# A hybrid RG-LRU and attention decoder trunk on eight cores: constants after the first FFN, weight loads issued after the first X blocks, epsilon inside the X rows, post-norm sums on VectorE, the last block in halves

## The chip, the cores and the metric

The kernel runs on all eight cores of one Trainium2 chip. Each core computes one sequence of the batch, with its own copy of the weights in fp32, and no core talks to another. The metric is the device time in microseconds of the slowest core; a profile shows one execution, on its slowest core.

## What is computed

Two layers, each made of a half-step SwiGLU FFN, a mixer and a second half-step FFN, each between two RMS norms and with a residual. The mixer of the first layer is a recurrent block (RG-LRU), that of the second a sliding-window attention.

```python
D_MODEL = 1024; BATCH = 8; SEQ = 4096; DEPTH = 2; D_FF = 2816; RMS_EPS = 1e-6

def rms_norm(x, g):
    y = x * lax.rsqrt(jnp.mean(x * x, axis=-1, keepdims=True) + RMS_EPS)
    return y * g

def swiglu(x, w_gate, w_up, w_down):
    return (jax.nn.silu(x @ w_gate) * (x @ w_up)) @ w_down

for layer in range(DEPTH):
    f = swiglu(rms_norm(h, norm_ffn[layer, 0, 0]), ...)
    h = h + 0.5 * rms_norm(f, norm_ffn[layer, 0, 1])
    hn = rms_norm(h, norm_mix[layer, 0])
    m = rglru_mixer(hn, ...) if layer % 2 == 0 else swa_sink_attention(hn, ...)
    h = h + rms_norm(m, norm_mix[layer, 1])
    f = swiglu(rms_norm(h, norm_ffn[layer, 1, 0]), ...)
    h = h + 0.5 * rms_norm(f, norm_ffn[layer, 1, 1])
```

## The kernel before

A core's 4096 rows are cut into 8 tiles of 512 rows, and each tile into 4 blocks (b0 to b3) of 128 rows. Tiles are worked in four pairs, and the two tiles of a pair are two streams (0 and 1) that go through the six stages ffn0, lru, ffn1, ffn2, attn and ffn3 a little apart, so that TensorE has matmuls of one while the other is in a norm. X holds a tile (`X[i]`, three buffers), XN its normed and transposed bf16 form, HY the normed rows before the transpose, BIG the FFN's hidden rows (22 chunks), FB the FFN's output, NS the small sums and scales of the norms, SG the SiLU results, RB seven buffers for rows of norm gains, and W eight slots for weight pieces of 128x2048 bf16 (16 matmuls of 512 columns each in the first half of an FFN).

A norm before a stage (`norm_in`) is, for each block: ScalarE squares the X rows with a running sum (L428), GpSimd adds epsilon (L389) and raises to the power -1/2 (L391), VectorE scales the rows into HY (L432), TensorE transposes (L456) and ScalarE copies to XN (L462); from the third tile pair on, most of these transposes are DMAs of SyncE's queue instead. The norm behind an FFN is, for each block: ScalarE squares each half of the output from PSUM with a running sum (L602), VectorE multiplies by the gain into FB (L607), GpSimd adds the two halves' sums (L385) and takes the power (L391), and VectorE adds the scaled rows to X (`residual`, L488). In the last stage each block of X is then stored to `out` by one DMA.

The FFN weights, 512 KB as bf16 and 1 MB as the fp32 in HBM, are loaded by GpSimd's DMA queue with a cast (L1093). Some pieces are stored once to a bf16 scratch `wscr` (L1105, on SyncE's queue) and reloaded from there (L1085, SyncE's queue). X, gain rows and outputs also go through SyncE's queue (L331), and each queue takes its DMAs in order: one that waits holds all behind it. A slot of W is refilled when its last reader is done, and, where it was stored, when the store has landed. The first eight loads have no reader to wait for and are held back by `G.gate`: the first by the X load of block b2 of tile 0, the others by the last GpSimd operation of the first norm.

The order on each engine comes from a list scheduler that runs twice (`emit`): first over all operations with costs of its own for each, then with the weight loads inserted. At each step it takes, within a window of 10 operations on ScalarE and VectorE, 4 on GpSimd and 16 on SyncE, the one that can start first; among those within 0.05 us of each other the smallest `rem` wins. So an operation that is removed or made cheaper on paper moves others in the whole program. Constants of the mixers (NSINK, CL) are computed behind the first X load by two small ScalarE activations (exp and ln) and four VectorE operations.

## Time and profile before

| | |
|---|---|
| median of the three executions | 4567.15 us (4565.64, 4567.15, 5442.91) |
| the profiled execution | 4565.9 us; span of its slowest core 4564.9 us |
| spans of the eight cores | 4550.1 to 4564.9 us |
| granted TensorE clock, each core | 0.995 to 0.997 |
| TensorE (PE) busy | 4471.9 us, 98% of the span, 21952 matmuls |
| VectorE / ScalarE / GpSimd busy | 45% / 42% / 17% |
| DMA | mean 181 GB/s; busy share 0.9 in the first third, 0.4 to 0.7 later |
| chain that ended last | PE 86% of the span, DMA 3%, issue 3%, VectorE 3%, GpSimd 2%, ScalarE 2% |

One row of a timeline is an instruction or several of a kind in a row: its start in us from the span's start, how long, the engine, the line, the operation and its tiles, the count, and in brackets how long the engine had been idle before it and what released it. SPq is SyncE issuing a DMA; a DMA issue of GpSimd carries POOL and L1093. An engine that idles costs time only where TensorE comes to wait for it.

### The profile page before, as it was taken

Reading aid. Unit: us, or ns where it says so; the run is one execution under the profiler, and the core shown is the slowest. Engines: PE = TensorE matmul, PEld = TensorE weight load, DVE = VectorE, ACT = ScalarE, POOL = GpSimd, SP = SyncE. Lnnn points to the kernel's source line nnn. Section 1 sums busy time; section 2 is a strip of 40 time slices with the busy share of each in tenths; the row PEclk is TensorE's granted clock in tenths of the full one; section 3 lists DMA queues with packets and bytes.
Section 4 is the critical chain, followed back from the end, with each engine's and each line's share of the span. In section 5 each row is a group of like instructions: output and inputs, shape, how many; then the busy total and the mean of one; then the engine's idle time right before and its main releaser. Section 6 shows DMA issues by size and latency. Waiting matters only on the chain.

```text
span 4564.9 us, 70906 instructions; the slowest of 8 cores (4550.1 to 4564.9 us)
## 1 busy us (share of the span) xinstructions
PE 4471.9 (98%) x21952; PEld 2032.5 (45%) x21952; DVE 2074.5 (45%) x3764; ACT 1927.9 (42%) x3857; POOL 775.6 (17%) x1247
## 2 busy tenths in 40 slices
PE   7999999999999999999999999999999999999999
PEld 3444444444444444444444444444444444444444
DVE  2366323663235542367323654246622456326572
ACT  2456323563235642367223553235622556225451
POOL 2231222222211121111111102112011120111110
PEclk9999999999999999999999999999999999999999
DMA  9998999889986965747765455556665544555654
GB/s 192 177 196 171 184 184 195 179 191 211 198 212 195 216 202 169 202 138 188 233 194 161 143 166 175 167 163 176 179 223 190 158 157 156 172 168 153 179 171 140
DMA packets 339550, 824.29 MB, mean 181 GB/s; under 512 B 143728, under 2 KB 143984, under 8 KB 339184
## 3 DMA queue, kind: packets, MB, share of 16 engines
q1 hardware_dynamic: 289792, 640.95, 43.7%
q0 software_dynamic: 49392, 178.80, 25.1%
q8 instruction: 187, 3.06, 0.3%
q14 instruction: 179, 1.47, 0.1%
HBM read 871.02 MB, written 98.04 MB: 212 GB/s over the span
## 4 chain that ended last, share of the span: by engine, by line
PE 86%; DMA 3%; issue 3%; DVE 3%; POOL 2%; ACT 2%; SPq 0%; POOLq 0%; DVEq 0%; ACTq 0%
PE psall L338 85%; POOL NS L391 1%; DMA W<-wgu 1%; PE psall L456 1%; POOL NS L389 1%; DVE X L488 1%; DMA X<-x 1%; DMA W<-wscr 0%; DMA W<-wdn 0%; ACT JK L525 0%; DMA wscr<-W 0%; PE psall L883 0%; ACT L834 0%; DVE HY L432 0%; DVE FB L522 0%
## 5 line engine op out<-in xcount | busy, mean ns | idle before, releaser
L338 PE MATMUL psall<-XN,W 128*128 128x512 bf16 x12864 | 2834.2, 380 | 22.8 <-ACT XN L462 8.4
L338 PEld LDWEIGHTS psall<-XN,W 128*128 128x128 bf16 x12864 | 1249.7, 98 | 1544.4 <-issue 79.5
L338 PE MATMUL psall<-W,BIG 128*128 128x512 bf16 x5632 | 1232.1, 379 | 3.6 <-ACT JK L602 1.9
L573 DVE TENSOR_TENSOR BIG<-SG,psall 128x512 bf16<-128x512 bf16 x704 | 479.7, 685 | 1157.8 <-PE psall L338 1116.6
L571 ACT ACTIVATE SG<-psall 128x512 bf16<-128x512 f32 x704 | 415.7, 596 | 1223.0 <-PE psall L338 1096.7
L338 PEld LDWEIGHTS psall<-W,BIG 128*128 128x128 bf16 x5632 | 549.0, 98 | 658.9 <-issue 6.1
L607 DVE TENSOR_TENSOR FB<-psall,RB 128x512 f32<-128x512 f32 x256 | 175.5, 690 | 688.8 <-PE psall L338 340.3
L602 ACT ACTIVATE JK<-psall 128x512 bf16<-128x512 f32 x256 | 152.5, 596 | 769.7 <-PE psall L338 751.7
L391 POOL TENSOR_TENSOR NS<-NS,NHALF 128x1 f32<-128x1 f32 x384 | 341.3, 891 | 52.8 <-POOL NS L389 12.6
L432 DVE SCALAR_TENSOR_TENSOR HY<-X,NS,RB 128x1024 bf16<-128x1024 f32 x192 | 245.9, 1284 | 114.0 <-POOL NS L391 112.3
L389 POOL TENSOR_SCALAR NS<-NS 128x1 f32<-128x1 f32 x256 | 110.0, 430 | 972.7 <-ACT JK L525 870.6
L488 DVE SCALAR_TENSOR_TENSOR X<-FB,NS,X 128x1024 f32<-128x1024 f32 x192 | 246.3, 1283 | 55.5 <-POOL NS L391 51.3
L338 PE MATMUL psall<-W,HY 128*128 128x512 bf16 x1024 | 237.6, 382 | 9.2 <-DVE HY L730 9.2
L611 POOL TENSOR_SCALAR NS<-NS 128x1 f32<-128x1 f32 x128 | 37.5, 293 | 1224.1 <-ACT JK L602 1222.8
L1093 POOL DMA_DIRECT2D W<-wgu x209 | 114.8, 550 | 674.7 <-PE psall L338 614.3
L428 ACT ACTIVATE JK<-X 128x1024 bf16<-128x1024 f32 x192 | 202.5, 1055 | 57.5 <-DVE X L488 18.3
L571 ACT ACT_TABLE_LOAD x122 | 156.5, 1283 | 9.2 <-PE psall L338 5.7
L338 PEld LDWEIGHTS psall<-W,HY 128*128 128x128 bf16 x1024 | 97.6, 98 | 137.1 <-issue 27.6
L385 POOL TENSOR_TENSOR NS<-NS 128x1 f32<-128x1 f32 x128 | 98.6, 771 | 297.8 <-DVE FB L607 291.9
L525 ACT ACTIVATE JK<-FB 128x1024 bf16<-128x1024 f32 x64 | 67.6, 1056 | 191.2 <-DVE FB L522 188.8
L462 ACT ACTIVATE XN<-psall 128x1024 bf16<-128x1024 bf16 x112 | 112.8, 1021 | 68.9 <-PE psall L456 68.8
L670 DVE SCALAR_TENSOR_TENSOR BIG<-BIG,PV 128x512 f32<-128x512 f32 x192 | 130.6, 746 | 0.0
(90 smaller groups left out, 2454.4 us busy)
## 6 DMA issues: line engine op xcount, KB each, us to landing
W<-wscr SPq DMA_DIRECT2D x877, 512.0 KB, 4.0
W<-wgu POOLq DMA_DIRECT2D x209, 512.0 KB, 9.6
wscr<-W SPq DMA_DIRECT2D x153, 512.0 KB, 8.8
W<-wdn POOLq DMA_DIRECT2D x87, 512.0 KB, 8.8
RB<-rows SPq DMA_DIRECT2D x56, 512.0 KB, 7.3
W<-wmix POOLq DMA_DIRECT2D x43, 512.0 KB, 8.3
X<-x SPq DMA_DIRECT2D x32, 512.0 KB, 7.8
out<-X SPq DMA_DIRECT2D x32, 512.0 KB, 6.5
```

The source lines that it names most:

```text
L338: ins = e.matmul(out() if callable(out) else out, lhsT=lhs() if callable(lhs) else lhs, rhs=rhs() if callable(rhs) else rhs, start=st, sto ...
L389: pool(s, lambda e: e.tensor_scalar(out=NS[s][:, i:i + 1], in0=NS[s][:, i:i + 1], scalar1=add, scalar2=None, op0=ALU.add), [("NS", s, i)], ...
L391: pool(s, lambda e: e.tensor_tensor(out=NS[s][:, o:o + 1], in0=NS[s][:, i:i + 1], in1=NHALF[:, :], op=ALU.pow), [("NS", s, i), "NHALF"], [ ...
L428: act(s, lambda e: e.activation(out=JK[s][:, :], in_=X[xb][:, b, :], func=AF.Square, scale=1.0 / 32, accum_out=NS[s][:, 16 + b:17 + b]), [ ...
L432: dve(s, lambda e: e.scalar_tensor_tensor(out=HY[s][:, b, :, :], in0=X[xb][:, b, :].rearrange("p (c q) -> p c q", c=NCH), scalar=NS[s][:, ...
L488: dve(s, lambda e: e.scalar_tensor_tensor(out=X[xb][:, b, :].rearrange("p (h t) -> p h t", h=2), in0=FB[s][:, c:c + d + 1:d, :], scalar=R, ...
L571: act(s, lambda e, g=g, hg=hg: e.activation(out=SG[s][:, g, :], in_=PS[hg.bank], func=AF.Silu), [hg], [("SG", s, g)], tab=("silu",), ps=[hg])
L573: dve(s, lambda e, g=g, j=j, hu=hu: e.tensor_tensor(out=A[:, j, :], in0=SG[s][:, g, :], in1=PS[hu.bank], op=ALU.mult), [("SG", s, g), hu], ...
L602: act(s, lambda e, b=b, h=h, h2=h2: e.activation(out=JK[s][:, 0:512], in_=PS[h.bank], func=AF.Square, scale=1.0 / 16, accum_out=NS[s][:, h ...
L607: dve(s, lambda e, c=c, h=h, h2=h2: e.tensor_tensor(out=FB[s][:, c, :], in0=PS[h.bank], in1=GR[:, h2 * 512:(h2 + 1) * 512], op=ALU.mult), ...
L670: dve(s, lambda e, kk=kk, cc=cc, c=c: e.scalar_tensor_tensor(out=XBv[:, cc, :], in0=PREv[:, cc, kk:kk + T], scalar=PV[:, CW + kk * 8 + c:C ...
L1093: return e.dma_start(out=W[:, p.slot, 0:ncols], in_=ap[:, 0:ncols])
```

## The change

- The four constants' operations leave the start and stand behind the first FFN of tile 0 (`derived`), after its chunk 21.
- A one-column SiLU activation at the very start has ScalarE load the table that the FFN needs; before, the first table load stood ahead of the first square.
- The first eight weight loads: pieces 0 and 1 are held by the X load of block b0, pieces 2 and 3 by that of b1, pieces 4 to 7 by the last GpSimd operation of the first norm.
- Each X row gets four more columns that hold 32 times the root of epsilon; the square before a stage runs over 1025 columns, which puts epsilon into its sum, and GpSimd's add (L389) falls away there. It stays behind the mixers.
- The sum of the two halves behind an FFN (L385) goes from GpSimd to VectorE.
- For the last tile, the FFN's gain products and sums take `rem` -1, that is they go ahead of what could start at the same time; and the residual and the store of its last block are made in two halves of 512 columns.

```diff
@@ constants of the kernel, tiles
+PAD = 4
-        X = [sb(f"X{i}", [128, 4, D], F32) for i in range(NX)]
+        X = [sb(f"X{i}", [128, 4, D + PAD], F32) for i in range(NX)]
@@ before the first norm
+        for i in range(NX):
+            dve(P, lambda e, i=i: e.memset(X[i][:, :, D:D + PAD], 32.0 * EPS ** 0.5), [], ["XEPS"], n=16)
+        act(P, lambda e: e.activation(out=CL[:, 0:1], in_=NHALF[:, :], func=AF.Silu), ["NHALF"], ["CL"], n=1,
+            ps_in=False, tab=("silu",))
@@ def rsqrt(s, o, i, add, rem=None)
-                pool(s, lambda e: e.tensor_tensor(out=NS[s][:, i:i + 1], in0=NS[s][:, i:i + 1],
+                dve(s, lambda e: e.tensor_tensor(out=NS[s][:, i:i + 1], in0=NS[s][:, i:i + 1],
...
-            else:
+            elif add is not None:
@@ def norm_a
-            act(s, lambda e: e.activation(out=JK[s][:, :], in_=X[xb][:, b, :], func=AF.Square, scale=1.0 / 32,
+            act(s, lambda e: e.activation(out=JK[s][:, 0:D + 1], in_=X[xb][:, b, 0:D + 1], func=AF.Square, scale=1.0 / 32,
...
-            rsqrt(s, 20 + b, 16 + b, EPS)
+            rsqrt(s, 20 + b, 16 + b, None)
@@ def residual
+            parts = ((0, 1), (1, 2)) if final and k + 1 == ntiles and b == 3 else ((0, 2),)
+            for lo, hi in parts:
...
+                    [("FB", s, x) for x in cs] + [("NS", s, 12 + b), ("X", xb, b)], [xk], n=512 * (hi - lo), ptr=1)
@@ def ffn
-            if len(G.gate) == 1:
+            if len(G.gate) == 2:
                 G.gate.append([o for o in G.ops if o.eng == "pool"][-1])
+                first = -1.0 if final and k + 1 == ntiles else None
...
-                        rsqrt(s, 12 + b, 4 + b, 8 + b)
+                        rsqrt(s, 12 + b, 4 + b, 8 + b, first)
@@ the loads of the first X blocks, and the stages
-                if (s, b) == (0, 2):
+                if s == 0 and b < 2:
                     G.gate.append(o)
...
                         ffn(s, k, si, int(st[3]), final)
+                        if (k, si) == (0, 0):
+                            derived()
@@ def plan_weights
-        held = [gate[i > 0]] if p.prev is None else [max(p.prev.ops, key=lambda x: pos[id(x)]), p.prev.load] + p.prev.keep
+        held = [gate[min(i // 2, 2)]] if p.prev is None else [max(p.prev.ops, key=lambda x: pos[id(x)]), p.prev.load] + p.prev.keep
```

The numbers of lines shift: what is L338, L391, L432, L456, L488, L607 and L1093 before is L339, L396, L437, L461, L498, L619 and L1110 after; the sum L385 becomes L390, the add L389 becomes L394.

Place one is GpSimd's queue in the first norm of tile 0. `xl0_0` to `xl0_2` are the semaphores of the X loads of blocks b0 to b2. First the kernel before, then the changed one:

```order
L389 TENSOR_SCALAR NS<-NS 128x1 [waits s_act]
L391 TENSOR_TENSOR NS<-NS,NHALF 128x1 [waits s_pool,s_dve]
L389 TENSOR_SCALAR NS<-NS 128x1 [waits s_act]
L1093 DMA W<-wgu 128x2048 [waits xl0_2]
L391 TENSOR_TENSOR NS<-NS,NHALF 128x1 [waits s_pool]
L389 TENSOR_SCALAR NS<-NS 128x1 [waits s_act]
L391 TENSOR_TENSOR NS<-NS,NHALF 128x1 [waits s_pool]
L389 TENSOR_SCALAR NS<-NS 128x1 [waits s_act]
L391 TENSOR_TENSOR NS<-NS,NHALF 128x1 [waits s_pool]
L1093 DMA W<-wgu 128x2048 [waits s_pool]
L1093 DMA W<-wgu 128x2048 x6
```

```order
L1110 DMA W<-wgu 128x2048 [waits xl0_0]
L1110 DMA W<-wgu 128x2048
L396 TENSOR_TENSOR NS<-NS,NHALF 128x1 [waits s_act,s_dve]
L1110 DMA W<-wgu 128x2048 [waits xl0_1]
L1110 DMA W<-wgu 128x2048
L396 TENSOR_TENSOR NS<-NS,NHALF 128x1 [waits s_act] x3
L1110 DMA W<-wgu 128x2048 [waits s_pool]
L1110 DMA W<-wgu 128x2048 x3
```

Four weight loads now stand ahead of the second power, two of them right behind the landing of b0, and the four adds are gone.

Place two is GpSimd's queue between the second half of ffn1 and the first norm of ffn2, stream 0, first pair. `ws6`, `ws0`, `ws5` and `ws7` are stores to the scratch out of slots 6, 0, 5 and 7 of W. L391 and L396 that wait on `s_dve` or stand right behind L385 are powers of the norm behind ffn1, those behind L389 or on `s_act` alone are powers of the norm before ffn2. Before, then after:

```order
L1093 DMA W<-wgu 128x2048 [waits s_pe,w4,ws4]
L385 TENSOR_TENSOR NS<-NS 128x1 [waits s_act,s_pool,s_dve]
L1093 DMA W<-wgu 128x2048 [waits s_pe,w6,ws6]
L391 TENSOR_TENSOR NS<-NS,NHALF 128x1 [waits s_pool]
L385 TENSOR_TENSOR NS<-NS 128x1 [waits s_act,s_dve]
L391 TENSOR_TENSOR NS<-NS,NHALF 128x1 [waits s_pool]
L385 TENSOR_TENSOR NS<-NS 128x1 [waits s_act,s_dve]
L391 TENSOR_TENSOR NS<-NS,NHALF 128x1 [waits s_pool]
L385 TENSOR_TENSOR NS<-NS 128x1 [waits s_act,s_dve]
L389 TENSOR_SCALAR NS<-NS 128x1 [waits s_act]
L391 TENSOR_TENSOR NS<-NS,NHALF 128x1 [waits s_pool]
L1093 DMA W<-wgu 128x2048 [waits s_pe,w0,ws0]
```

```order
L1110 DMA W<-wgu 128x2048 [waits s_pe,w1]
L624 TENSOR_SCALAR NS<-NS 128x1 [waits s_act] x4
L396 TENSOR_TENSOR NS<-NS,NHALF 128x1 [waits s_dve] x3
L1110 DMA W<-wgu 128x2048 [waits s_pe,w5,ws5]
L396 TENSOR_TENSOR NS<-NS,NHALF 128x1 [waits s_act]
L396 TENSOR_TENSOR NS<-NS,NHALF 128x1 [waits s_dve]
L396 TENSOR_TENSOR NS<-NS,NHALF 128x1 [waits s_act] x2
L1110 DMA W<-wgu 128x2048 [waits s_pe,w0,ws0]
L1110 DMA W<-wgu 128x2048 [waits w7,ws7]
L1110 DMA W<-wgu 128x2048 [waits s_pe,wr4]
L1110 DMA W<-wgu 128x2048 [waits s_pe,w1]
L396 TENSOR_TENSOR NS<-NS,NHALF 128x1 [waits s_act]
```

The load that waits for `ws6` stood ahead of the first power; now three powers run before the first load that waits for a store. The power of the last block stands behind four loads, of which two wait for stores.

Place three is SyncE's queue where the X tile of the second pair's stream 0 (buffer X2) is loaded, while the first pair's stream 0 is in ffn3 and its stream 1 in attention. Before, then after:

```order
L331 DMA RB1<-rows 128x1024 [waits rb1,s_dve]
L331 DMA X2<-x 128x1024 [waits s_dve]
L1105 DMA wscr<-W 128x2048 [waits w1]
L331 DMA RB2<-rows 128x1024 [waits rb2,s_dve]
L331 DMA X2<-x 128x1024 [waits s_dve]
L1105 DMA wscr<-W 128x2048 [waits w4]
L331 DMA X2<-x 128x1024 [waits s_dve]
L1105 DMA wscr<-W 128x2048 [waits w4]
L331 DMA X2<-x 128x1024 [waits s_dve]
```

```order
L332 DMA RB1<-rows 128x1024 [waits rb1,s_dve]
L332 DMA X2<-x 128x1024 [waits s_dve]
L332 DMA RB2<-rows 128x1024 [waits rb2,s_dve]
L332 DMA X2<-x 128x1024 [waits s_dve]
L1122 DMA wscr<-W 128x2048 [waits w0]
L332 DMA X2<-x 128x1024 [waits s_dve]
L1122 DMA wscr<-W 128x2048 [waits w6]
L1122 DMA wscr<-W 128x2048 [waits w3]
L1122 DMA wscr<-W 128x2048 [waits w5]
L332 DMA X2<-x 128x1024 [waits s_dve]
```

A store that waits for a weight load stood between the X loads of b0 and b1; now b1's follows b0's with only a load of gain rows between, and stores stand behind it.

## Rows read from the trace of the kernel before

**Rows 1.** Windows: stretch, its length, busy us by engine, PEclk, DMA share, GB/s.
```profile
0.00:90.00 90.00, 66.44 (x326) 30.67 (x327) 22.00 (x36) 29.13 (x44) 23.66 (x46) 1.00 0.94 196
90.00:1400.00 1310.00, 1276.33 (x6372) 585.47 (x6371) 569.74 (x1022) 558.54 (x1072) 297.70 (x513) 0.99 0.93 191
1400.00:4540.00 3140.00, 3113.34 (x15185) 1409.44 (x15184) 1475.00 (x2699) 1337.43 (x2733) 448.32 (x680) 1.00 0.59 176
```

**Rows 2.** PE's waits: line, releaser: us in total, times, longest one.
```profile
PE psall L456 <- DVE HY L432: 27.7, 24, 11.1
...
PE psall L338 <- DMA W<-wgu: 4.8, 6, 1.2
```

**Rows 3.** Timeline of the start: start us, us, engine, instruction [idle before <-releaser].
```profile
5.74 1.28 ACT L428 ACT_TABLE_LOAD   x1 [5.74 <-DMA X<-x]
...
11.87 1.06 ACT L428 ACTIVATE JK<-X 128x1024 bf16<-128x1024 f32 x1 [0.64 <-DMA X<-x]
12.35 0.78 POOL L1093 DMA_DIRECT2D W<-wgu  x1 [0.74 <-DMA X<-x]
...
17.93 3.80 POOL L1093 DMA_DIRECT2D W<-wgu  x7 [0.55 <-POOL NS L391]
...
21.29 24.02 PE L338 MATMUL psall<-XN,W 128*128 128x512 bf16 x97 [1.37 <-ACT XN L462]
```

**Rows 4.** Windows around the first weight loads (columns as in rows 1).
```profile
10.00:12.00 2.00, 0.94 (x8) 0.77 (x8) 0.80 (x1) 1.28 (x3) 0.22 (x1) 1.00 1.00 285
12.00:22.00 10.00, 3.81 (x27) 2.60 (x27) 4.17 (x7) 6.23 (x10) 8.34 (x13) 1.00 0.55 105
```

**Rows 5.** Timeline of PE, 40 to 90 us.
```profile
64.24 0.61 PE L456 MATMUL psall<-IDENT,HY 128*128 128x128 bf16 x8 [0.92 <-DVE HY L432]
...
85.40 45.05 PE L338 MATMUL psall<-XN,W 128*128 128x512 bf16 x208 [1.16 <-DMA W<-wgu]
```

**Rows 6.** Timeline of the end.
```profile
4552.40 0.19 POOL L385 TENSOR_TENSOR NS<-NS 128x1 f32<-128x1 f32 x1 [13.19 <-DVE FB L607]
...
4558.24 1.24 POOL L385 TENSOR_TENSOR NS<-NS 128x1 f32<-128x1 f32 x1 [0.20 <-DVE FB L607]
4559.62 0.55 POOL L391 TENSOR_TENSOR NS<-NS,NHALF 128x1 f32<-128x1 f32 x1
4560.27 1.28 DVE L488 SCALAR_TENSOR_TENSOR X<-FB,NS,X 128x1024 f32<-128x1024 f32 x1 [0.84 <-POOL NS L391]
```

**Rows 7.** Timeline, 500 to 520 us (second FFN to third FFN).
```profile
501.15 0.57 POOL L1093 DMA_DIRECT2D W<-wgu  x1 [3.12 <-DMA wscr<-W]
...
513.67 1.01 PE L456 MATMUL psall<-IDENT,HY 128*128 128x128 bf16 x8 [3.80 <-DVE HY L432]
...
514.48 3.62 PE L338 MATMUL psall<-XN,W 128*128 128x512 bf16 x8
```

**Rows 8.** Groups of instructions: out<-in xcount | busy, mean ns of one | idle before.
```profile
L462 ACT ACTIVATE XN<-psall 128x1024 bf16<-128x1024 bf16 x112 | 112.8, 1021 | 68.9 <-PE psall L456 68.8
```

**Rows 9.** X tiles, 0 to 75 us: time from a DMA's issue to its landing.
```profile
DMA to landing us min/median/max: 4.6/10.0/22.1
```

**Rows 10.** Timeline, 296 to 352 us (first recurrent stage).
```profile
305.88 1.28 DVE L488 SCALAR_TENSOR_TENSOR X<-FB,NS,X 128x1024 f32<-128x1024 f32 x1 [0.77 <-POOL NS L391]
...
307.08 0.21 DVE L727 COPY HST<-FB 128x1 f32<-128x1 f32 x2
...
308.75 5.28 PE L338 MATMUL psall<-W,HY 128*128 128x512 bf16 x12 [8.63 <-DVE HY L730]
...
346.97 2.52 PE L338 MATMUL psall<-SG,W 128*128 128x512 bf16 x8 [3.02 <-DVE SG L679]
```

**Rows 11.** Timeline, 936 to 950 us (first attention stage).
```profile
944.03 1.06 ACT L428 ACTIVATE JK<-X 128x1024 bf16<-128x1024 f32 x1 [11.13 <-DMA X<-x]
...
945.89 0.61 PE L338 MATMUL psall<-BIG 64*128 64x256 bf16 x4 [4.83 <-ACT BIG L789]
```

**Rows 12.** Timeline, SyncE's queue, 905 to 948 us.
```profile
926.16 0.72 SPq L331 DMA_DIRECT2D X<-x  x1
```

63 lines of the change are left out of this document (34 added, 29 removed).

## The prediction

> **What bounds the kernel now.** I read the page first: PE is busy 98% of the span on 21952 matmuls that the change leaves as they are. So the change can only move what PE waits. The windows by stage say where that is: 90.0 - 66.4 = 23.6 us in the first 90, 1310.0 - 1276.3 = 33.7 us up to 1400, and 3140.0 - 3113.3 = 26.7 us in the long rest [rows 1]; of the page's 4564.9 - 4471.9 = 93.0 the last 9 lie around and behind the last matmuls. The granted clock is 0.99 to 1.00 in them, so it gives little back. The list of PE's waits names the releasers: VectorE's scaling before the transposes, 27.7 us in 24 waits, of which one of 11.1 is the start, and weight loads 4.8 us in 6 waits [rows 2]. Everything to win is in these 93 us, 2% of the span, and in a dozen places. I took the timeline at the start, at the end and at each wait above 3 us, and looked in the order of the changed kernel at what stands there.
>
> **The start, term 1.** Before, the first block's square waits for the table load at 5.74 (1.28 us), the square of b2 for its X block at 11.87, the first weight load goes out at 12.35 and the other seven from 17.93, and the first real matmul starts at 21.29 [rows 3]. The DMA engines are full at 10 to 12 us and 0.55 busy at 12 to 22 [rows 4]: 4.5 us of DMA time lie idle there. PE then waits for weights, last at 85.40, 4.8 us in all [rows 2, 5]. With the loads issued from about 5.8 us (b0 lands by 5.74) the weight transfers come up to 4.5 us earlier.
>
> What it costs: pieces 0 and 1 now share the DMA engines with the X blocks b1 to b3. Those were in by about 12.8 (full share until 12, a falling one after; b2's square ends at 13.1 [rows 3, 4]). From about 7.5, when the first bytes of piece 0 can move, they have some 5.0 us of DMA time left. If both queues get the same share, b3 lands at 7.5 + 2 x 5.0 = 17.5. Behind its landing come the square 1.06 [rows 3], the power 0.55 and a pass of VectorE over 1024 columns 1.28 [rows 6], eight transposes 1.01 [rows 7], the copy to XN 1.02 [rows 8] and about 1.1 for the sum's read-out and five hops: 6.0 us, so PE starts at 23.5, 2.2 later. That X blocks do slow down beside weights is in the trace: alone the first takes 4.6 us from issue to landing, beside weight loads up to 22.1 [rows 9]. The bounds: no slowdown, and the chain without adds, DMA issue and constants between starts PE at about 19.7 (-1.6); at one share in three the X blocks need 15 us, and PE starts at 28.0 (+6.7).
>
> The end of this stage is the later of two chains. By DMA it comes 4.5 us earlier. By PE it moves by the later start less the waits that vanish, 4.8 for weights and 0.92 for stream 1's first transpose [rows 5], whose power now stands ahead of the weight load: 2.2 - 5.7 = -3.5. I take **-3.5**, range -4.5 to +1.0. The table load and the constants save nothing by themselves: b3's landing is behind them.
>
> The Trainium skill, DMA: Bandwidth & Descriptors, section on queues, rings and completion order, says that each DMA engine takes turns between its queues a packet at a time. So loads that are issued behind X blocks still take turns with them: this rule speaks against the change. With turns of like length it gives the 2.2 that I take, with a weight turn twice as long +6.7 and +1.0 for the stage. Rows 9 agree with the sharing, and don't tell the share.
>
> **Terms 2 to 5, waits that the new order touches.**
> 2. At 308.75 PE waits 8.63 us for L730 of the recurrent stage. VectorE works off four residuals before it, the last after 0.77 of idling [rows 10] (L488). In the changed order three stand ahead of it. That takes out 1.28 + 0.77, and puts some 0.15 of sums in (two copies of one column take 0.21 [rows 10]): **-1.9**, range -2.1 to 0.
> 3. At 346.97 PE waits 3.02 us for SG of stream 1 [rows 10]. The changed order has 16 matmuls instead of 8 between the last transpose and this place: 8 x 0.217 (45.05 / 208 [rows 5]) of the wait are filled. **-1.7**, range -1.7 to 0.
> 4. At 513.67 PE waits 3.80 us for HY, and the next 8 matmuls take 3.62 [rows 7], where 8 x 0.217 and the tail of the last would be 1.9, so they run at half the pace: 5.5 us in all. The chain is late because a weight load that waits 3.12 us for a store stands in GpSimd's queue ahead of the first power, at 501.15 [rows 7]; in the changed order three powers run before such a load, and the adds are gone. But the transposes are placed 8 matmuls (1.7 us) earlier. **-4.0**, range -5.5 to 0.
> 5. At 945.89 PE waits 4.83 us because ScalarE sat 11.13 us on an X block [rows 11], whose load went out only at 926.16 [rows 12], in the queue behind a store that waits for a weight load. In the changed order no store stands between b0's load and b1's. The X block then lands in time unless its gain rows hold it. **-4.8**, range -4.9 to 0.
>
> **Term 6, the shorter norm.** Without L389, and with L385 off GpSimd, a norm's chain is 0.4 us shorter for a block, and up to 1.2 for the last, where the sum sat out VectorE's residual: L385 takes 0.19 us alone and 1.24 beside it [rows 6]. The scheduler however uses all of this to put the transposes 8 matmuls earlier in 12 places. Small waits for HY (12.8 us outside the start and 513.67 [rows 2, 7]) so stay about as they are: **0**, range -5 to +5. The cover is the other stream's matmuls. The 128 sums cost VectorE about 0.1 to 0.15 us each, 19 us at most, beside PE; the wider square and the memsets cost under 0.1.
>
> The Trainium skill, SBUF — State Buffer, section on who interferes with whom, says that a GpSimd operation reading SBUF is blocked for the whole of a VectorE operation with two SBUF inputs. The two durations of L385 agree. By that rule the power stays exposed, and what leaves is only the add's turn, no more than in term 6.
>
> **Term 7, the constants.** They now stand behind chunk 21 of tile 0's FFN: one table load there, where ScalarE waits for PE, and one back before the next SiLU, in the turn from ffn0 to the recurrent stage, where transposes wait on ScalarE. A load is 1.28 [rows 3]. **+0.5**, range 0 to 1.3.
>
> **Term 8, the end.** From the residual of b2 (ended 4559.43) to that of b3 lie 0.84 us with the add (1.24, blocked) and the power (0.55) [rows 6]. Without the add -0.3. Four sums on VectorE, which is the bound here, +0.4; two half residuals of about 0.75 for one of 1.28, +0.2; the last store moves half the bytes, about -0.6. **-0.3**, range -1.5 to +0.5.
>
> **Term 9, waits that are new.** The order changes in all engines over the whole program; weights, stores and reloads stand in other places in three in-order queues. The trace of before has five waits of 3 to 9 us between 300 and 1400 that come from just such places; I remove or shorten four and can't expect that none comes in. One of the size of 513.67 with its slow matmuls: **+5.5**, range 0 to +15.
>
> **The sum.** -3.5 - 1.9 - 1.7 - 4.0 - 4.8 + 0 + 0.5 - 0.3 + 5.5 = -10.2. The profiled execution took 4565.9 us: 4555.7. The median of the runs is 1.25 above it: **4557 us**.
>
> **Rivals.**
> A. Forecast: -3 to -22 us, centre 4557. For it: terms 2 to 5 rest on named rows and the printed order.
> B. The waits move and don't shrink: what is won at 308, 347, 513 and 945 comes back elsewhere, since the planner knows neither blocked powers nor late stores. The start's -3.5 and little else stays: 4564, between 4561 and 4567. Against it: the places found have less ahead of them, and I saw no new wait of that kind except the next.
> C. Slower: the power of b3 in the turn at 501 us stands behind four loads, two of which wait for stores. That a late DMA can hold an engine 11.13 us is seen elsewhere [rows 11]. If the power is held until such a store lands, stream 0's fourth transpose is late by as much less about 4 us of cover; with 16 us it costs 12 and the slow matmuls 1.7, in place of term 4's -4.0 and term 9's 5.5: -10.2 + 4.0 - 5.5 + 13.7 = +2.0, 4569. It decides from a hold of about 14 us on. Against it: a store held GpSimd 3.12 us there before [rows 7].
> D. The early loads do nothing (they only share with X): term 1 is 0, 4560.5, inside A.
>
> **Chances.** A with D 0.66, B 0.24, C 0.10. Range 4545 to 4569: below it lie cases in which nearly all terms reach their good ends and no wait comes in (under 1 in 10), above it C beyond its threshold (under 1 in 10). What a measurement of this kernel tells from no change is about 2%, 91 us. PE's whole idle time is 93 us, so faster by 2% would need all of it: 0.01. Slower by 2% would need nine waits of 10 us more: 0.01. Within: 0.98.
>
> **What would show it.** In the profile after: W loads issued from 5.8 us and DMA share near 1 from 8 to 22; first matmul of L339 at 20 to 28 and hardly any weight waits up to 90, the wait-free stretch beginning at 80 to 84; the wait before L743's reader under 7; no HY wait of 3 us near 500; no ScalarE idling on X<-x near 930. Wrong would make it: a first matmul behind 28, a GpSimd load waiting over 5 us for `wscr` ahead of a power, or PE idle before 1400 above 60 us.

## The result, and the profile after

The kernel after takes 4547.4 us, the kernel before 4565.7 (medians of 16 runs each, measured together). The ratio is 0.9951, interval 0.9935 to 0.9967: 15 to 30 us less, centre 22. The forecast was 4557, 9 us less, so the direction was right, the time lies inside the stated range (4545 to 4569), and the size was half of what came. The profiled execution of the kernel after took 4544.4 us; its slowest core is core 3, with a span of 4543.4.

For differences of a few us the text below uses the **mean core span**: the time from a core's first to its last instruction, averaged over cores and executions. In some executions the cores of one die (four of the eight), or two cores of it, run at a lower clock whatever the kernel: the mean core span leaves out that die, the ratio leaves out the executions in which a die is over 1% longer by it, and the medians count all. The ± is one standard error, with the cores taken as independent. The runs were made on several chips, and the mean core span of the kernel before is 4556 to 4564 us on them; so each run is set against executions of the kernel before on its own chip, and only then against another run.

TensorE's waits in the kernel after, core 3 (line, releaser: us in total, times, longest one), to be set beside [rows 2]:

```profile
PE psall L461 <- DVE HY L437: 22.8, 11, 10.2
PE psall L339 <- DVE HY L743: 8.1, 1, 8.1
PE psall L339 <- ACT XN L467: 7.1, 3, 2.9
PE psall L339 <- DMA W<-wdn: 5.8, 2, 4.8
PE psall L339 <- DMA W<-wscr: 5.8, 3, 3.1
...
PE psall L339 <- DMA W<-wgu: 1.4, 1, 1.4
```

The waits for HY fell from 27.7 us in 24 to 22.8 in 11. Of the 22.8, 10.2 is the start. So 13 small waits are gone, and that is the main thing that the prediction did not see. Averaged over the eight cores they fell from 25.1 waits to 11.3, but only from 25.7 us to 23.2: between 105 and 2051 us 7.6 us of small waits for HY left, and behind that waits for HY grew from 2.8 to 5.8 us. The weight loads of wgu make one wait in place of six; a load of wdn makes a new one of 4.8. Averaged over the eight cores, all waits of TensorE together fell from 80.7 to 63.7 us.

Windows of the same core, to be set beside [rows 1] (stretch, length, busy us by engine, granted clock, DMA share, GB/s):

```profile
0.00:90.00 90.00, 69.45 (x351) 33.28 (x352) 22.45 (x36) 28.62 (x44) 18.41 (x39) 1.00 1.00 206
90.00:1400.00 1310.00, 1290.15 (x6479) 593.68 (x6478) 587.41 (x1091) 580.49 (x1100) 243.47 (x421) 0.99 0.93 196
```

TensorE idles 20.6 us in the first 90 (23.6 before) and 19.9 up to 1400 (33.7 before). The start, the tail and three of the places that the prediction named (start us, us, engine, instruction [idle before <- releaser]):

```profile
6.58 1.31 POOL L1110 DMA_DIRECT2D W<-wgu  x2 [3.71 <-DMA X<-x]
16.16 1.06 ACT L433 ACTIVATE JK<-X 128x1025 bf16<-128x1025 f32 x1 [1.98 <-DMA X<-x]
21.91 8.37 PE L339 MATMUL psall<-XN,W 128*128 128x512 bf16 x31 [1.37 <-ACT XN L467]
...
302.06 4.15 PE L339 MATMUL psall<-W,HY 128*128 128x512 bf16 x12 [8.09 <-DVE HY L743]
...
336.63 1.89 PE L339 MATMUL psall<-SG,W 128*128 128x512 bf16 x8 [0.95 <-DVE SG L692]
...
486.91 9.89 PE L339 MATMUL psall<-W,BIG 128*128 128x512 bf16 x32 [4.76 <-DMA W<-wdn]
...
503.54 0.61 PE L461 MATMUL psall<-IDENT,HY 128*128 128x128 bf16 x8
...
4537.67 0.16 DVE L390 TENSOR_TENSOR NS<-NS 128x1 f32<-128x1 f32 x1
4539.57 1.42 DVE L498 SCALAR_TENSOR_TENSOR X<-FB,NS,X 128x512 f32<-128x512 f32 x2 [0.51 <-POOL NS L396]
```

The first weight loads go out at 6.58 and block b3 lands at 16.2, so the first real matmul starts at 21.91. The wait behind the recurrent stage's last operation is nearly as long as before (8.09 for 8.63 [rows 10]). The next one shrank from 3.02 to 0.95, the stall at 514 [rows 7] is gone, and 4.76 us at 487 are new.

**Where the time went.** TensorE issues the same 21952 matmuls in both kernels, so the start of the n-th matmul can be compared between the two traces. The table gives after less before, the median over the eight cores, and how it changes in each stretch:

| stretch, us of before | difference at its end | change | of it |
|---|---|---|---|
| 0 to 105 | -4.6 | -4.6 | start |
| 105 to 390 | -11.3 | -6.7 | -1.1 at 309, -4.6 around 347, -1.0 small waits |
| 390 to 495 | -8.6 | +2.7 | the new wait for wdn |
| 495 to 540 | -12.5 | -3.9 | the stall at 514 |
| 540 to 891 | -16.1 | -3.6 | small waits, most of them for HY |
| 891 to 967 | -22.2 | -6.1 | the stall at 946 |
| 967 to 2051 | -30.0 | -7.8 | seven small waits for HY (3.2 us of idling), waits for `wscr` (2.0 to 0.7) and what is not idle time; -6.3 of it at 1455 to 1660 |
| 2051 to the end | -22.2 | +7.8 | new waits, 4.9 of it at 2,900 to 3,300 |

The idling that a wait shows is less than what it costs: at the place shown under "How epsilon does it" the eight transposes of a block wait 0.35 us and come 0.51 later (1.82 for 1.31). That is a part of the 3.4 us by which the change from 967 to 2051 is larger than the fall of all waits there (7.8 to 3.4 us); the rest was not traced.

### The profile page after: what moved, and what is told of

Its sections match the earlier page's. It is cut to its first block, busy times and chain, and to the rows that moved or that the text cites. A ratio compares the mean times of both kernels' runs of the same rounds, so it can differ in the third digit from the quotient of the medians.

```text
span 4543.4 us, 70237 instructions; the slowest of 8 cores (4522.4 to 4543.4 us)
## 1 busy us (share of the span) xinstructions
PE 4462.7 (98%) x21952; PEld 2031.4 (45%) x21952; DVE 2079.1 (46%) x3896; ACT 1927.7 (42%) x3859; POOL 586.5 (13%) x926
## 3 DMA queue, kind: packets, MB, share of 16 engines
q0 software_dynamic: 49248, 177.76, 25.1%
## 4 chain that ended last, share of the span: by engine, by line
PE 88%; DMA 4%; DVE 2%; issue 2%; ACT 2%; POOL 1%; SPq 1%; DVEq 0%; ACTq 0%; POOLq 0%
PE psall L339 86%; DMA W<-wgu 2%; DMA W<-wdn 1%; PE psall L461 1%; DMA W<-wscr 1%; POOL NS L396 1%; DVE X L498 0%; SPq L453 0%; DMA wscr<-W 0%; ACT L847 0%; PE psall L896 0%; DMA FB<-BIG 0%; ACT SG L847 0%; DVE HY L437 0%; ACT JK L536 0%
## 5 line engine op out<-in xcount | busy, mean ns | idle before, releaser
L339 PE MATMUL psall<-XN,W 128*128 128x512 bf16 x12864 | 2826.9, 380 | 18.8 <-ACT XN L467 7.1
L339 PEld LDWEIGHTS psall<-XN,W 128*128 128x128 bf16 x12864 | 1247.9, 98 | 1532.5 <-issue 63.5
L339 PE MATMUL psall<-W,BIG 128*128 128x512 bf16 x5632 | 1235.4, 380 | 12.4 <-DMA W<-wdn 5.8
L339 PEld LDWEIGHTS psall<-W,BIG 128*128 128x128 bf16 x5632 | 549.6, 98 | 671.8 <-issue 21.5
L619 DVE TENSOR_TENSOR FB<-psall,RB 128x512 f32<-128x512 f32 x256 | 175.6, 689 | 726.3 <-PE psall L339 364.4
L396 POOL TENSOR_TENSOR NS<-NS,NHALF 128x1 f32<-128x1 f32 x384 | 329.3, 867 | 572.2 <-DVE NS L390 411.8
L498 DVE SCALAR_TENSOR_TENSOR X<-FB,NS,X 128x1024 f32<-128x1024 f32 (+1 forms) x193 | 245.9, 1275 | 43.4 <-POOL NS L396 41.5
L437 DVE SCALAR_TENSOR_TENSOR HY<-X,NS,RB 128x1024 bf16<-128x1024 f32 x192 | 241.0, 1280 | 51.4 <-POOL NS L396 50.8
L339 PE MATMUL psall<-W,HY 128*128 128x512 bf16 x1024 | 237.3, 382 | 8.3 <-DVE HY L743 8.1
L433 ACT ACTIVATE JK<-X 128x1025 bf16<-128x1025 f32 x192 | 203.6, 1060 | 86.9 <-DVE X L498 53.4
L1110 POOL DMA_DIRECT2D W<-wgu x210 | 114.5, 546 | 709.2 <-PE psall L339 631.6
L624 POOL TENSOR_SCALAR NS<-NS 128x1 f32<-128x1 f32 x128 | 35.2, 276 | 1254.9 <-ACT JK L614 1254.5
L339 PEld LDWEIGHTS psall<-W,HY 128*128 128x128 bf16 x1024 | 97.6, 98 | 136.3 <-issue 26.9
L394 POOL TENSOR_SCALAR NS<-NS 128x1 f32<-128x1 f32 x64 | 35.4, 553 | 916.2 <-ACT JK L536 915.9
L831 DVE COPY_PREDICATED psall<-UPPER,psall 128x256 f32<-128x256 uint16 x248 | 97.4, 420 | 66.2 <-PE psall L339 66.0
## 6 DMA issues: line engine op xcount, KB each, us to landing
W<-wgu POOLq DMA_DIRECT2D x210, 512.0 KB, 11.7
```

The lines of the kernel that those rows point to most:

```text
L339: ins = e.matmul(out() if callable(out) else out, lhsT=lhs() if callable(lhs) else lhs, rhs=rhs() if callable(rhs) else rhs, start=st, sto ...
L396: pool(s, lambda e: e.tensor_tensor(out=NS[s][:, o:o + 1], in0=NS[s][:, i:i + 1], in1=NHALF[:, :], op=ALU.pow), [("NS", s, i), "NHALF"], [ ...
L433: act(s, lambda e: e.activation(out=JK[s][:, 0:D + 1], in_=X[xb][:, b, 0:D + 1], func=AF.Square, scale=1.0 / 32, accum_out=NS[s][:, 16 + b ...
L437: dve(s, lambda e: e.scalar_tensor_tensor(out=HY[s][:, b, :, :], in0=X[xb][:, b, 0:D].rearrange("p (c q) -> p c q", c=NCH), scalar=NS[s][: ...
L498: dve(s, lambda e, xs=xs, cs=cs: e.scalar_tensor_tensor(out=xs.rearrange("p (h t) -> p h t", t=512), in0=FB[s][:, cs[0]:cs[-1] + 1:d, :], ...
L619: dve(s, lambda e, c=c, h=h, h2=h2: e.tensor_tensor(out=FB[s][:, c, :], in0=PS[h.bank], in1=GR[:, h2 * 512:(h2 + 1) * 512], op=ALU.mult), ...
```

## Experiments

Three theories. **Theory 1**: the gain comes from the new order that the planner makes when some operations are gone or cheaper. **Theory 2**: it comes from the shorter norm chain itself, with epsilon out of GpSimd's way and the sums on VectorE, whatever the order. **Theory 3**: the early weight loads bring a part of their own.

### The parts alone

**e1_frozen: the chain without the order.** All engines keep the order of before; the adds of EPS vanish from GpSimd's list and the sums stand on VectorE behind the multiply that feeds them.

```diff
-pool: NS[16+b] += EPS          (before each of 192 input-norm powers)
+Square reads X[.., 0:D+1], whose last column holds 32*sqrt(EPS)
-pool: NS[4+b] += NS[8+b]       (before each FFN's post-norm power)
+dve:  the same, right behind the multiply with GR; every other instruction stays in its place
```

(The edits of e1_frozen and e2_order are given in short form.)

> The kernel before with its order of all instructions kept as it is; only the work itself is changed: epsilon stands in the X rows (no GpSimd add of EPS) and the post-norm sums run on VectorE right behind the gain multiply. Every other instruction stands where it stood. Theory 1 (the gain of the full change comes from the new order that the planner makes, and from the loads at the start): only the waits for a norm shrink, by the 0.2 to 1.2 us of an add each, the order keeps all waits of 3 us and more: -1 to -5 us against before, and no W<-wdn wait at 487. Theory 2 (the gain comes from the shorter norm chain itself, whatever the order): -12 to -18 us, the waits of 308.75, 346.97, 513.67 and 945.89 gone or halved.

Measured: mean core span -14.4 ± 1.9 us against before (24 core spans). But the two long stalls that theory 2 wanted gone stand in its trace (core 1):

```profile
513.64 0.65 PE L468 MATMUL psall<-IDENT,HY 128*128 128x128 bf16 x8 [2.85 <-DVE HY L444]
...
941.54 0.61 PE L340 MATMUL psall<-BIG 64*128 64x256 bf16 x4 [4.52 <-ACT BIG L801]
```

The HY waits went from 25.1 to 9.3 per core, all waits of TensorE from 80.7 to 75.4 us. There is no trace of before on this chip, where its mean core span is 7 us longer than in the trace of before read here, so the two traces can't say where all of the 14.4 lie. So the chain alone is worth more than half of the gain, as theory 2 says, though not at the places it named: what is seen to leave are small waits. The stalls at 514 and 946 belong to the order.

**e2_order: the order without the chain.** The kernel after in its own order, with the adds and sums back on GpSimd, each inside its power's step, and the square over 1024 columns.

```diff
+pool: NS[i] += EPS, or NS[i] += NS[8+b], and a wait for it
 pool: NS[o] = NS[i] ** -0.5
```

> The kernel after, in its own order, but with the adds of EPS and the post-norm sums back on GpSimd, each ahead of its power, and Square over 1024 columns as before. Theory 1 (the order and the start): -13 to -20 us against before, so within 5 us of the kernel after. Theory 2 (the shorter chain): it loses most of the gain, -7 to +3 us against before, -5 of it from the early weight loads at the start.

Measured: -3.8 ± 0.9 (ratio 0.9991, 0.9977 to 1.0005). Theory 1 falls as it stood. By the start of the same matmul the order had its gain at 514 and at 946 (-4.4 and -3.7), and lost it again: TensorE waits for HY 36.8 times per core, 41.3 us in all, where after has 11.3 times. The new order is tighter, and needs the shorter chain.

**e3_gate: the early loads alone.**

```diff
-if len(G.gate) == 1:
+if len(G.gate) == 2:
...
-if (s, b) == (0, 2): G.gate.append(o)
+if s == 0 and b < 2: G.gate.append(o)
...
-held = [gate[i > 0]]
+held = [gate[min(i // 2, 2)]]
```

> The kernel before with only the gates of the first weight loads changed (two pieces behind X block 0, two behind block 1, the rest behind the first norm's last power). Theory 3 (loads at the start carry a part of their own, by rows about the time that the last weight wait ends earlier, 85.40 to 80.02, less what the epsilon gives): -3.5 to -5 us against before, all of it won before 100 us, and the order of all later work unchanged. Rival (forecast D: first matmul held by the norm either way): 0 to +1 us.

Measured: +2.0 ± 1.1. Theory 3 fails for the edit alone, and the start's timeline (core 3) says why:

```profile
13.22 0.57 POOL L391 TENSOR_TENSOR NS<-NS,NHALF 128x1 f32<-128x1 f32 x1
...
19.18 0.17 DVE L953 TENSOR_SCALAR CL<-PV 128x16 f32<-128x16 f32 x1 [6.19 <-DMA PV<-pvec]
...
23.36 0.17 DVE L943 TENSOR_SCALAR NSINK<-BC 128x16 f32<-128x16 f32 x1 [4.01 <-DMA BC<-bcast]
23.54 2.48 DVE L432 SCALAR_TENSOR_TENSOR HY<-X,NS,RB 128x1024 bf16<-128x1024 f32 x2
24.94 0.78 PEld L456 LDWEIGHTS psall<-IDENT,HY 128*128 128x128 bf16 x8 [11.06 <-issue]
...
28.55 2.72 PE L338 MATMUL psall<-XN,W 128*128 128x512 bf16 x6 [1.37 <-ACT XN L462]
```

The small tables of constants, PV and BC, are issued beside the early weights and land at 19.2 and 23.3; before, on the same core, BC landed at 14.0. The constants derived from them stand in VectorE's queue ahead of the norm's multiplies, though the scale of b2 was ready at 13.8. TensorE's weight loads idle 11 us, and the first L338 matmul starts at 28.55.

**e4_const: the constants alone,** moved behind the first FFN as in the full change, with the Silu table loaded at the start.

> The kernel before with only the constants moved behind the first FFN and the Silu table loaded at the start. The planner makes its order anew with these few instructions in another place. If the moved work is all that counts: -0.5 to +1 us, term 7 of the prediction. If any new order moves the waits (the gain of the full change is then partly the luck of an order): a difference of over 3 us to either side after 100 us, made up of single waits that are in one of the two traces alone.

Measured: +0.7 ± 0.9 (ratio 0.9998, 0.9984 to 1.0011). Worth nothing alone, and the small new order that it brings costs nothing that can be measured.

### Which part of the chain

A turn is the eight transposes of one block. Epsilon and the sums were not measured apart in the kernel before as it is: e7_eps and e8_sums gave no time, nor did the repeats e5_before and e6_after. From here on the kernels turn all blocks on TensorE: TURN, which sends the turns of tiles 4 to 7 to DMA, is set behind the last tile. Up to about 2,220 us the order is word for word that of before.

```diff
-TURN = (2, 0)
+TURN = (99, 0)
```

**n0_before: the base.**

> The kernel before with one number changed: TURN is (99, 0), so that the blocks of tiles 4 to 7 are turned on TensorE like those of tiles 0 to 3, and none by DMA. The order up to about 2,220 us is that of the kernel before, word for word. It is the base of the three kernels beside it, which have the same number. Both theories: up to 2,200 us its waits are those of before (8.6 near 309, 3.0 near 347, 3.8 near 514, 4.8 near 946, each within 1.5 us); behind it TensorE has 112 blocks of 1.0 us and the turns of attention more to do, so +80 to +160 us in all.

Measured: +37.5 ± 1.1 against before (ratio 1.0080). Less than the 80 to 160 expected. There are 80 more blocks to turn, not 112, and 64 smaller turns of attention. And a block's eight transposes take 1.01 us only beside an idle TensorE; in a full stream they move the next matmul by 0.45 us, as the rows further down show, 36 us for the 80.

**n2_eps: epsilon alone, in the base's order.**

> The base in its own order, with epsilon in the X rows alone (no GpSimd add ahead of the 256 input-norm powers); the post-norm sums stay on GpSimd. Both parts together gave -14 us by the mean core span. If the waits of TensorE for HY (the input norm, 27.7 us in 24) are the place of the gain: -7 to -11 us against the base up to 2,200 us. If the gain is the sums' (the last norm of an FFN, whose add waits on GpSimd behind VectorE's work): -2 to -5 us.

Measured: -26.4 ± 1.1 against n0_before, of which -12 up to 2,050 us by the start of the same matmul (median of the cores) and the rest in the half where TensorE has more blocks to turn. The adds that fall away are 192; the text above counts the 64 behind the mixers with them, and these stay. The HY waits per core went from 33.3 to 5.8, which is 11.6 us of idling; all waits of TensorE fell from 67.2 to 49.9. The other 9 us of the gain are no idle time: 7 of them are busy time of TensorE, and a turn's row is up to 1.01 us behind an idle TensorE and 0.61 in a full stream. TensorE, core 1, n0_before and then n2_eps:

```profile
PE psall L456 <- DVE HY L432: 31.8, 33, 12.0
```

```profile
PE psall L465 <- DVE HY L441: 17.7, 5, 11.6
```

**n3_sums: the sums alone, in the base's order.**

> The base in its own order, with the post-norm sums alone on VectorE; epsilon is still added on GpSimd. If the gain is the input norm's: -2 to -6 us against the base up to 2,200 us. If it is the sums': -9 to -12 us. If the two parts shorten the same waits, each alone gives over half, and the two sum to more than 18 us.

Measured: +1.6 ± 1.1. The sums are worth nothing by themselves; epsilon carries all of the chain's gain.

**How epsilon does it.** Behind many stages stand four turns, 4 matmuls apart. Here is such a place in the kernel before, core 2, without SyncE and the weight loads of TensorE:

```profile
1455.35 1.28 DVE L488 SCALAR_TENSOR_TENSOR X<-FB,NS,X 128x1024 f32<-128x1024 f32 x1 [0.96 <-POOL NS L391]
...
1455.77 1.30 POOL L391 TENSOR_TENSOR NS<-NS,NHALF 128x1 f32<-128x1 f32 x1 [0.21 <-ACT JK L428]
...
1459.04 0.22 POOL L389 TENSOR_SCALAR NS<-NS 128x1 f32<-128x1 f32 x1
1459.05 1.28 DVE L432 SCALAR_TENSOR_TENSOR HY<-X,NS,RB 128x1024 bf16<-128x1024 f32 x1 [0.53 <-POOL NS L391]
...
1459.47 1.30 POOL L391 TENSOR_TENSOR NS<-NS,NHALF 128x1 f32<-128x1 f32 x1 [0.21 <-POOL NS L389]
...
1460.49 0.61 PE L456 MATMUL psall<-IDENT,HY 128*128 128x128 bf16 x8 [0.20 <-DVE HY L432]
1460.85 0.22 POOL L389 TENSOR_SCALAR NS<-NS 128x1 f32<-128x1 f32 x1
1460.87 1.29 DVE L432 SCALAR_TENSOR_TENSOR HY<-X,NS,RB 128x1024 bf16<-128x1024 f32 x1 [0.53 <-POOL NS L391]
...
1462.30 0.61 PE L456 MATMUL psall<-IDENT,HY 128*128 128x128 bf16 x8 [0.35 <-DVE HY L432]
```

VectorE's multiply of block b and GpSimd's add for block b+1 start together. The power can only start behind the add, 0.42 us after the multiply, and runs 1.30 us in place of 0.57 alone, so it ends 0.44 us behind the multiply. The next multiply needs it and starts 1.82 us after this one (1460.87 - 1459.05). TensorE's own pace is 1.31 us: 4 matmuls at 0.217 and 0.45 for the transposes. The chain is the slower, and TensorE waits 0.2 to 0.35 at each block. The same place in the kernel after, core 2:

```profile
1431.74 2.36 POOL L396 TENSOR_TENSOR NS<-NS,NHALF 128x1 f32<-128x1 f32 x3 [0.21 <-POOL NS L394]
...
1432.41 1.28 DVE L498 SCALAR_TENSOR_TENSOR X<-FB,NS,X 128x1024 f32<-128x1024 f32 x1 [0.96 <-POOL NS L396]
...
1433.61 4.87 DVE L437 SCALAR_TENSOR_TENSOR HY<-X,NS,RB 128x1024 bf16<-128x1024 f32 x4
...
1434.50 0.80 POOL L396 TENSOR_TENSOR NS<-NS,NHALF 128x1 f32<-128x1 f32 x1 [0.39 <-ACT JK L433]
...
1435.80 0.70 POOL L396 TENSOR_TENSOR NS<-NS,NHALF 128x1 f32<-128x1 f32 x1 [0.50 <-ACT JK L433]
...
1437.60 0.61 PE L461 MATMUL psall<-IDENT,HY 128*128 128x128 bf16 x8
1438.04 1.03 PE L339 MATMUL psall<-W,BIG 128*128 128x512 bf16 x4
1438.90 0.61 PE L461 MATMUL psall<-IDENT,HY 128*128 128x128 bf16 x8
```

Four multiplies in 4.87 us, 1.2 apart, for the powers now run one block ahead. The power of b0, the second of the three from 1431.74 on, needs no add; it begins 0.1 us ahead of VectorE's residual (1432.41) and takes 0.54, where before the power of b0 came behind its add, beside the residual, and took 1.30 (1455.77). From then on each power still ends about 0.4 us behind the VectorE operation that it began beside (1435.30, and the first multiply ends at 1434.89), but that is the operation of the block before its own: b2's scale is there at 1435.30, and b2's multiply starts at 1436.0. 1.2 is below 1.31, and TensorE waits for nothing. In n2_eps, with the order of before, four multiplies at the same place take 4.87 us as well, and the turns come 1.31 apart. Over the whole kernel, VectorE's idling ahead of this multiply halves (busy, mean ns | idle before), before (core 7) and after (core 3):

```profile
L432 DVE SCALAR_TENSOR_TENSOR HY<-X,NS,RB 128x1024 bf16<-128x1024 f32 x192 | 245.9, 1284 | 114.0 <-POOL NS L391 112.3 <-POOL NS L389 1.0
```

```profile
L437 DVE SCALAR_TENSOR_TENSOR HY<-X,NS,RB 128x1024 bf16<-128x1024 f32 x192 | 241.0, 1280 | 51.4 <-POOL NS L396 50.8 <-issue 0.4
```

The Trainium skill, SBUF — State Buffer, section on who interferes with whom, says that a VectorE instruction with two SBUF inputs contends with a GpSimd instruction that reads SBUF, and that the ports that they share are an exclusive lock. The trace agrees: the power takes 0.57 alone and 1.30 beside the multiply, and each of those that begin beside one ends 0.41 to 0.44 us behind its end.

**n4_gate_const: the two edits at the start together.**

> The base with the gates of the first weight loads and the constants moved together, and the Silu table loaded at the start; nothing of the norm changed. The gates alone gave no gain, since the constants' operands (BC landed at 23.3 us in place of 15.7) stood ahead of the norm's multiply on VectorE, and the first L339 matmul came at 29 us. Theory 3 (the two edits pay only together): the first L339 matmul at 22 to 25 us, the last weight wait of the start over by 82 us, and -3.5 to -5 us at 100 us against the base. Rival (the loads are bound by the queue's transfers in any case): -1 to +1 us at 100 us. Behind 100 us both: -2 to +2 us more from the new order.

Measured: -1.4 ± 1.1 at the end, -5.2 at 100 us (mean of the six cores that count there; single ones -2 to -10). The first L338 matmul starts at 22.1 us (core 0):

```profile
22.11 6.14 PE L338 MATMUL psall<-XN,W 128*128 128x512 bf16 x18 [1.37 <-ACT XN L464]
```

(The 15.7 us above is when VectorE first used BC in the kernel before; it had landed at 14.0.) Theory 3 holds in this form: with the constants out of the way, BC's late landing holds nobody. Of the gain at 100 us a part was given back by stalls of the new order further on.

### Do the parts add up, and what does an order do?

**n1_after: the full change on the same base.**

> The kernel after with TURN (99, 0), the counterpart of n0_before. Epsilon alone gave -26 us against n0_before by the mean core span, the sums +2, gates and constants -1. If the parts add up and the order brings nothing of its own: -25 to -31 us. If the new order brings a gain of its own: -33 us or more. If the parts overlap: -20 us or less.

Measured: +5.2 ± 0.8 against before, so -32.3 ± 1.4 against n0_before. The parts by themselves sum to -26.4 + 1.6 - 1.4 = -26.2. The order brings -6 ± 2 more, with the changes at the tail, which no run takes apart.

**n8_oldgate: n1_after with the gates of before.** The diff is the one under e3_gate, reversed.

> n1_after with the first weight loads gated as before (one piece behind X block 2, the rest behind the first norm's last power), all orders but GpSimd's loads the same. If the early loads pay once the constants are out of the way: 3 to 5 us later than n1_after at 100 us and at the end. Rival (the loads are bound elsewhere, the start's gain is epsilon's and the constants'): within 1.5 us.

Measured: +2.9 ± 1.1 against n1_after. The waits for weights at the start come back (core 0):

```profile
78.74 3.61 PE L339 MATMUL psall<-XN,W 128*128 128x512 bf16 x16 [1.65 <-DMA W<-wgu]
82.96 9.23 PE L339 MATMUL psall<-XN,W 128*128 128x512 bf16 x42 [0.60 <-DMA W<-wgu]
```

So the early loads are worth about 3 us in the full change and nothing without the moved constants.

**n7_poolsum: n1_after with the sums on GpSimd, planned anew.**

```diff
-dve(s, ... NS[i] += NS[add] ..., n=1, rem=rem)
+pool(s, ... NS[i] += NS[add] ...)
```

> n1_after with the post-norm sums back on GpSimd, planned anew. In the frozen order their place made +1.6 us of difference. If the sums' place means nothing: within 4 us of n1_after. If the sums on VectorE shorten the last norm of each FFN where TensorE waits for it: +5 us or more. If VectorE's share of them costs: -4 us or less.

Measured: +11.7 ± 1.0. In the frozen order the same operations on the same engines made 1.6 the other way, so this is the order's doing: 6.9 of it fall between 880 and 950 us, where this wait stands in its trace (core 0):

```profile
939.13 0.61 PE L339 MATMUL psall<-BIG 64*128 64x256 bf16 x4 [6.69 <-ACT BIG L802]
```

**n9_cost, n10_cost110, n11_cost135, n13_cost160, n14_cost200: one number of the planner.** The instructions are those of n1_after; only the duration with which the planner reckons GpSimd's power differs (0.85 in both kernels), and with it the order.

```diff
-pool(s, ... op=ALU.pow ..., dur=0.85)
+pool(s, ... op=ALU.pow ..., dur=0.6)      (1.1, 1.35, 1.6, 2.0)
```

> n1_after with one number of the planner changed: GpSimd's power is planned with 0.6 us in place of 0.85, as the rows have it (0.55 to 0.60). The instructions are the same, their order is another. It says how far an order alone moves the time. Theory 2 (orders are worth little in sum): within 6 us of n1_after, with other waits at other places. Theory 1: over 8 us to either side.

> n1_after with the power planned at 1.1 us in place of 0.85 (n9_cost had 0.6: +23.5 us against n1_after). The instructions are the same. Slack theory: TensorE's turns stand later behind each norm, the small waits for HY stay few: -6 to +2 us against n1_after. Luck theory: anywhere from -15 to +25, with no course over 0.6, 0.85, 1.1 and 1.35.

> n1_after with the power planned at 1.35 us, which is what the plan of the kernel before has for add and power together. Slack theory: as n10_cost110 or a little better on the small waits, -8 to +2 us against n1_after. Luck theory: over 8 us away from n10_cost110 to either side.

> n1_after with the power planned at 1.6 us. Against the kernel before by mean core span the four so far are +28.7 (0.6), +5.2 (0.85), +8.3 (1.1), -6.6 (1.35). Slack theory: the waits for HY are few already at 1.35, more slack gives nothing more: -10 to 0. If 1.35 was a lucky order: +3 to +12.

> n1_after with the power planned at 2.0 us. Slack theory: -8 to +8 us against before, since turns planned far too late begin to hold the matmuls that read them, with waits for XN in place of HY. If 1.35 was a lucky order: +3 to +15.

Measured, mean core span against before, and TensorE's waits per core:

| planned power, us | against before | HY waits | their us | all waits, us |
|---|---|---|---|---|
| 0.6 | +28.7 ± 1.0 | 28.9 | 32.0 | 64.8 |
| 0.85 | +5.2 ± 0.8 | 8.0 | 17.7 | 44.6 |
| 1.1 | +8.3 ± 0.8 | 9.9 | 20.3 | 47.5 |
| 1.35 | -6.6 ± 0.6 | 5.0 | 16.1 | 38.3 |
| 1.6 | +2.3 ± 0.8 | 5.0 | 16.9 | 51.5 |
| 2.0 | +43.8 ± 1.2 | 8.4 | 39.5 | 80.8 |

A number nearest to the time that the power takes alone gave an order 23.5 us slower than 0.85: the planner put the turns where a blocked power can't have HY ready. With more slack the HY waits go down to five a core, as the slack theory said, and stay there from 1.35 to 1.6. The remaining 9 us between 1.35 and 1.6 are not HY's. In the trace of 1.6 a load of wdn is late for 4.5 to 7.1 us at one matmul on every core, where the longest such wait of 1.35 is 1.0 (core 0 of 1.6):

```profile
PE psall L461 <- DVE HY L437: 17.9, 5, 10.4
PE psall L339 <- DMA W<-wdn: 8.1, 3, 6.3
PE psall L339 <- DVE HY L743: 7.3, 1, 7.3
```

That part is the luck of an order: from 0.85 to 1.6 the HY waits stay few, and the times lie between -6.6 and +8.3 with no course. At 2.0 the turns are planned so late that long waits come back: behind the start's, HY is late by 8.12 us at 307, 4.73 at 2,618 and 5.33 at 3,756 (core 2). n11_cost135 is faster than before although it has the turns on TensorE (ratio 0.9979, 0.9968 to 0.9990). It doesn't beat the kernel after; 1.35 together with the turns by DMA was not run.

**n12_before_cost: slack in the kernel before.** n0_before with the power planned at 1.35 and nothing else; epsilon and sums stay on GpSimd.

> n0_before with the power planned at 1.35 us in place of 0.85; epsilon and sums are added on GpSimd as before, nothing else is changed. Slack theory: the planner's number does for the kernel before what the shorter chain did in the frozen order, -15 to -26 us against n0_before, and the waits for HY fall from 33 to under 12. Chain theory (the time that the add takes is what counts): -3 to +3 us. Luck theory: within 10 us of n0_before to either side, with waits at other places.

Measured: +10.0 ± 0.7 against before, so -27.5 ± 1.2 against n0_before, with 4.8 HY waits per core in place of 33.3. One number in the planner brought what removing 192 adds brought (-26.4); the two differ by less than what the luck of an order moves. At a place like the one shown above the turns now stand 8 matmuls apart and wait for nothing (core 1):

```profile
3699.84 0.61 PE L456 MATMUL psall<-IDENT,HY 128*128 128x128 bf16 x8
3700.29 1.89 PE L338 MATMUL psall<-W,BIG 128*128 128x512 bf16 x8
3702.01 0.61 PE L456 MATMUL psall<-IDENT,HY 128*128 128x128 bf16 x8
```

Turns every 2.17 us leave room for a chain of 1.82. So the chain was slower than the plan allowed for, and either may be changed.

## Why the prediction was right or wrong

| term | forecast | measured | by |
|---|---|---|---|
| 1 start | -3.5 | -4.6 | table of stretches |
| 2 + 3 waits at 309 and 347 | -3.6 | -5.7 (-1.1 and -4.6) | table |
| 4 stall at 514 | -4.0 | -3.9 | table |
| 5 stall at 946 | -4.8 | -6.1 | table |
| 6 shorter norm | 0 | -12.4 | small waits of the table; n2_eps |
| 7 constants | +0.5 | +0.7 ± 0.9 | e4_const |
| 8 end | -0.3 | -0.4 | last matmul to the end of the span, mean of the cores: 9.04 to 8.66 |
| 9 new waits | +5.5 | +10.5 | table |

Terms 1 to 6 and 9 sum to the table's -22.2; term 7 lies inside them, term 8 behind the last matmul. The forecast was -10.2.

**The step that failed is term 6.** It said that the scheduler uses the shorter chain to put the transposes 8 matmuls earlier, so that the small waits stay, and that what leaves is only the add's turn of 0.4 us. It reckoned with the delay of one chain. What counts in a row of four turns is the pace: 1.82 us for each block against TensorE's 1.31. Without the add the pace is 1.2, because each power runs a block ahead and is ready 0.7 us before its multiply starts: 0.6 us less for each block, and with it from above TensorE's pace to below it. The rows for it were there, the powers of 1.30 beside a multiply and HY's 112.3 us of idling on NS, and they were not looked up. The rule of the skill that the prediction quoted there was right; the conclusion that the power "stays exposed" was not, since what the rule delays is now the power of a later block. The -12.4 is what the table leaves for small waits: 6.5 us of it are idling for HY in 12 waits, some more is what such waits cost beyond their idling, and 1.3 are waits for `wscr`, which the shorter chain does not explain.

**Term 9** stood for one new stall of 5.5 us. There came 2.7 us at 487 (a wait of 4.76 on core 3, less on others) and 7.8 behind 2,051. The kind was right and the size half. Its miss of +5.0 hid two fifths of term 6's -12.4; that the total was off by no more than 12 us is so in part luck.

**Term 1** was 1.1 short, and its parts were near: b3 landed at 16.2 (17.5 forecast) and the first matmul started at 21.91 (23.5 forecast), while the last wait-free stretch began at 80.02 (80 to 84 forecast). The prediction's own rows give 18.8 and 28.5 for the two bounds of that start where it has 19.7 and 28.0; its -3.5 doesn't rest on them. Its saying that the constants "save nothing by themselves" is right and missed what they are for: left where they were, they cost the start its gain (e3_gate). Worth of the early loads by themselves in the full change: 2.9 ± 1.1.

**Terms 2 and 3.** The wait at 309 was to shrink by 1.9 and shrank by 0.5; 12 matmuls behind it took 4.15 for 5.28 on the cores shown, and the median core gained 1.1 in all. The wait at 347 shrank by 2.1 (1.7 forecast), and with it went the slow matmuls behind it, 2.52 us for 8 in [rows 10] and 1.89 after, and a wait of 1.14 for BIG L647 just ahead. **Terms 4 and 5** were right in place and in cause. The runs add that the order did both, not the adds: e1_frozen has both stalls, and e2_order has neither.

**Term 7 and 8** as forecast. The step from the residual of b2 to that of b3 shrank from 0.84 to 0.51; a sum takes 0.16 on VectorE.

**The rivals.** B, that the waits move and don't shrink, held for the order by itself (e2_order -3.8) and not for the full change. C didn't come: there is no wait at 501 to 514. D fell by n8_oldgate (+2.9 ± 1.1 without the early loads). **What would show it**: loads from 5.8 us (6.58), DMA share near 1 from 8 to 22 (1.02 to 1.05 from 10 to 22), no HY wait of 3 us near 500, idle before 1400 of 40 us (60 was the bound), ScalarE waits 2.6 us on X at 921 in place of 11.13: all nearly as said. The wait at L743's reader was to be under 7 and is 8.09.

**What stays open.** The order's own -6 us in n1_after is within what a change of one planner number does (-12 to +3 against 0.85 with few HY waits, +23 with many), so it can't be put down to any rule of the planner. The -22 of the table and the -14.4 - 3.8 = -18.2 of e1_frozen and e2_order leave 4 ± 2 us that only both together bring; that the tighter order needs the shorter chain would explain its sign, and its size was not traced. That a planned 1.35 is better than 0.85 by anything but luck is shown for n0_before, where 28 waits left, and not for the kernel after.
